# Six buffers for rounded weight halves and a ring of five weight rooms, in a hybrid decoder layer on eight cores

## The chip, the cores and the metric

The kernel runs on one Trainium2 chip, on all 8 cores at once. Each core owns 64 of the 512 positions and reads the whole set of weights. The metric is the device time of the slowest core in microseconds, the median over runs. Engines are named as in the profile: PE (TensorE; PEld is its weight load), DVE (VectorE), ACT (ScalarE), POOL (GpSimd), and SP, which here only issues transfers.

## The reference, cut to what matters

One layer: two recurrent head groups side by side (HGRN2 and GLA), an output projection, a squared-ReLU MLP and a gated embedding branch, all in float32, with S = 512 and D = 2048.

```python
u = rmsnorm(h, g_mix[l])
z = u @ w_in[l]                       # 2048 x 7184
hq, hf, hi, hg, gq, gk, gv, gr, ga = jnp.split(z, SPLIT_POINTS, axis=-1)
...
o_h = chunked_gated_recurrence(hq, k_h, hi, log_f)
o_g = chunked_gated_recurrence(cq * GLA_DK ** -0.5, ck, cv, log_alpha)
y = jnp.concatenate([y_h, y_g], axis=-1)      # both normed per head and gated
h = h + y @ w_out[l]                          # 2048 x 2048
m = rmsnorm(h, g_mlp[l]) @ w_up[l]            # 2048 x 8192
h = h + jnp.square(jax.nn.relu(m)) @ w_down[l]  # 8192 x 2048
gate = jax.nn.sigmoid(rmsnorm(h, g_ple[l]) @ w_pg[l])   # 2048 x 2048
h = h + gate * (p[l] @ w_pp[l])               # 256 x 2048
return rmsnorm(h, g_final)
```

## The kernel before, in words

**Blocks and halves.** Weights come from HBM in blocks of 128 x 2048 float32, which is 1024 KB each. The list `items` (223 entries, lines 343 to 368) holds all of them, and the four blocks of x, in the order of their transfers. In this text an item is named by its place in that list. Each weight block is used in two halves of 128 x 1024, and the halves are numbered by the order in which PE uses them, `hf` from 0 to 437. One half passes three engines: ACT rounds it into the buffer `w_hi` (`split_hi`, line 596), DVE subtracts the rounded part and writes the rest over the raw data (`split_lo`, line 982), and PE multiplies with both parts and then raises the semaphore `half_done`. So `w_hi` is held until PE is done with the half, and the room of the raw block is held until PE is done with both halves.

**Two parts of the program.** In the first part (halves 0 to 113) the input projection runs in seven pairs: a pair takes 4 + 4 blocks, one column block for all 512 positions (24 long matmuls to a half) and one for the core's own 64 positions (4 to a half), in turns. The chunked recurrence is woven in between by the functions `tasks`. The last pair is items 53 to 60 and halves 98 to 113; its even halves are the own ones (lines 1565, 1566), its odd ones the large ones (lines 1574 to 1576). In the second part the core works for its own 64 positions alone: w_out is items 61 to 76 (halves 114 to 145), w_up items 77 to 140, then w_down with w_pp in its midst, then w_pg up to item 222: 16 + 64 + 64 + 2 + 16 = 162 blocks.

**Stages.** `w_hi` has STAGES = 4 buffers of one half. ACT may round half `hf` when PE is done with half `hf - 4`:

```python
if hf >= STAGES:
    act.wait_ge(half_done, hf - STAGES + 1)        # line 590
```

**Rooms.** Blocks land in rooms of 8 KB a partition. RING = 6 of them (raw0 to raw5) serve weights alone. The others are tiles of the first part (u, t, z, V, kT and more) that are lent to the weights as soon as their last reader is done. A queue `order`, worked out while the program is built (lines 396 to 431), gives each item its room; `before[n]` is the item that had the room last. For the last pair and what follows it:

```python
if n == n_last + 6:                                  # item 59
    order.extendleft([ROOM_A + 1, ROOM_A])           # tiles 0 and 1 of u
if n == n_out:                                       # item 61, the first of w_out
    old = [slot_of[n_last + i] for i in range(6)]
    order = deque([old[0], old[1], ROOM_A + 2, old[2], ROOM_A + 3, old[3], ROOM_ZF, ROOM_Z, old[4], ROOM_T[0],
                   old[5], ROOM_H, ROOM_X, ROOM_T[1], ROOM_U_OWN, ROOM_A, ROOM_A + 1, ROOM_PP])
```

So w_out and w_up start in the rooms of the last pair's blocks, in the order in which these come free, between rooms lent by u and the others.

**Transfers.** SP goes through `items` in their order (line 452). Ahead of each it waits until the room is free, and then issues it at line 498. For a room that held a weight block the wait is

```python
sp.wait_ge(half_done, last_half[before[n]] + 1)      # line 462
```

and for a tile of u a count of halves of the last pair (line 468). Nothing that stands later in the list is issued while SP waits.

Of the kernel before, what the change touches and what calls it, by code (L numbers as in the profile page):

```python
# [97 lines left out]
HG_STEPS = (VALUE_STEPS, (2, 5, 8, 4, 7, 9, 11))  # L98
HG_SPACE = (3, 2)
FOLD_AT = {1: H_PAIR[2] + 5, 2: H_PAIR[3] + 5, 3: H_PAIR[4] + 5, 4: H_PAIR[5] + 6, 5: H_PAIR[6] + 3, 6: H_OUT + 3}  # L100
RING = 6
SCRATCH = 256
WARM = 26
STAGES = 4
PG_GROUPS = D // S

OUT_ORDER = (2, 3, 0, 1)
# [61 lines left out]
def build(nc, io):  # L169
    ctx = ExitStack()  # L170
    with ctx:
        def sb(name, shape, dt=F32):
            return ctx.enter_context(nc.sbuf_tensor(name, shape, dt))

        def sem(name):
            return ctx.enter_context(nc.semaphore(name))


        def next_address():
            return -(-nc.sbuf_base // 64) * 64  # L180
# [3 lines left out]
        ring_at = next_address()  # L184
        sb("ring", [P, RING, D])
        w_hi = sb("w_hi", [P, STAGES, HALF], F32R)
        u_own_at = next_address()
# [75 lines left out]
        small_landed, wa_landed, wa_zeroed = sem("small_landed"), sem("wa_landed"), sem("wa_zeroed")  # L263
        landed = [sem(f"landed{i}") for i in range(RING + 17)]
        last_landed = sem("last_landed")
# [118 lines left out]

        ROOM_T, ROOM_Z, ROOM_KT, ROOM_V, ROOM_A, ROOM_STAT = (RING, RING + 1), RING + 2, RING + 3, RING + 4, RING + 5, RING + 9
        ROOM_U_OWN, ROOM_CODES, ROOM_LEVELS, ROOM_PP, ROOM_ZF, ROOM_H, ROOM_X = range(ROOM_STAT + 1, ROOM_STAT + 8)

        u_tiles = {**{ROOM_A + g: g for g in range(UP_GROUPS)}, ROOM_ZF: 4, ROOM_H: 5, ROOM_X: 6, ROOM_PP: 7}
        room_at = [ring_at + i * D * 4 for i in range(RING)] + [t_at, t_at + D * 4, z_at, kT_at, V_at]
        room_at += [u_region + g * D * 4 for g in range(UP_GROUPS)]  # L390
# [3 lines left out]
        n_code, n_last, n_out = (list(first for first, _ in items).index(hf) for hf in (H_CODE, H_PAIR[-1], H_OUT))  # L394

        order = deque(list(range(RING)) + [ROOM_T[1], ROOM_STAT])
        slot_of, before, landed_at = [], [], []
        latest, landings = {}, [0] * len(rooms)
        for n, (first, _) in enumerate(items):
            if n == n_code:  # L400
                order.remove(ROOM_T[1])
                order.remove(ROOM_STAT)
            if n == n_last + 6:

                order.extendleft([ROOM_A + 1, ROOM_A])
            if n == n_out:

                old = [slot_of[n_last + i] for i in range(6)]
                order = deque([old[0], old[1], ROOM_A + 2, old[2], ROOM_A + 3, old[3], ROOM_ZF, ROOM_Z, old[4], ROOM_T[0],
                               old[5], ROOM_H, ROOM_X, ROOM_T[1], ROOM_U_OWN, ROOM_A, ROOM_A + 1, ROOM_PP])  # L410
            if n == n_out + 22:
                order.appendleft(ROOM_KT)
            if n == n_out + 25:
                order.extendleft([ROOM_CODES, ROOM_LEVELS, ROOM_V])
            while n >= n_out:
                if ROOM_A <= order[0] < ROOM_A + UP_GROUPS and first >= H_UP + 2 * KT * (order[0] - ROOM_A + 1) - 2:
                    order.popleft()
                elif order[0] == ROOM_PP and first >= H_DOWN or order[0] in (ROOM_ZF, ROOM_H, ROOM_X) and first >= H_UP:
                    order.popleft()
                else:  # L420
                    break
            slot = order.popleft()
            order.append(slot)
            slot_of.append(slot)
            before.append(latest.get(slot))
            landings[slot] += n > 2
            landed_at.append(16 * landings[slot])
            latest[slot] = n

        def raw_half(hf):  # L430
            n, part = place[hf]
            return rooms[slot_of[n]][:, part * HALF:(part + 1) * HALF]
# [5 lines left out]
        def landed_value(n, part=1):  # L438

            if part and n == len(items) - 1:  # L440
                return last_landed, 16
            if n == 2:
                return own_first_landed[part], 16
            return landed[slot_of[n]], landed_at[n]
# [5 lines left out]
        def _(sp):  # L450
            sp.dma_start(cols[:, :], io["cols"]).then_inc(cols_landed, 16)
            for n, (first, what) in enumerate(items):
                slot = slot_of[n]
                if before[n] is not None and (n < n_last or slot < RING or before[n] >= n_last):

# [119 lines left out]
        def _(act):  # L575
            act.preload_act_table_set("natural_log_exp_and_others")

            def split_hi(hf):
                if hf in (0, 2):
                    for i in range(2):  # L580
                        w = slice(i * S, (i + 1) * S)
                        if hf == 0:
                            x_hi(i)
                        act.wait_ge(w_first_landed[hf + i], 16)
                        act.activation(w_hi[:, hf % STAGES, w], raw_half(hf)[:, w], ACT.Copy)\
                            .then_inc(w_hi_ready if i else w_hi_first, 1)
                    return
                act.wait_ge(*landed_value(*place[hf]))
                if hf >= STAGES:
                    act.wait_ge(half_done, hf - STAGES + 1)  # L590
                if hf == H_ALL - 1:
                    for i in range(2):
                        w = slice(i * S, (i + 1) * S)
                        act.activation(w_hi[:, hf % STAGES, w], raw_half(hf)[:, w], ACT.Copy).then_inc(w_hi_ready, 1)
                    return
                act.activation(w_hi[:, hf % STAGES, :], raw_half(hf), ACT.Copy).then_inc(w_hi_ready, 1)  # L596

# [1296 lines left out]
def build_program():  # L1894
    nc = bass.Bass("TRN2", target_bir_lowering=False, dynamic_dma_scratch_size=SCRATCH)

    def given(name, shape):
        return nc.dram_tensor("in_" + name, shape, F32, kind="ExternalInput").ap()

    io = {  # L1900
        "xT": given("xT", (CHUNKS_OF, P, D)), "xT_own": given("xT_own", (P, KT, OWN)), "pT": given("pT", (P, 2, OWN)),
        "cols": given("cols", (P, N_COLS)), "const": given("const", (P, N_CONST)),
        "w_in": given("w_in", (IN_W // S, CHUNKS_OF, P, D)), "w_code": given("w_code", (P, D)),
        "w_gla_gate": given("w_gla_gate", (RANK, GLA_KW)),
        "w_out": given("w_out", (PG_GROUPS, CHUNKS_OF, P, D)), "w_up": given("w_up", (UP_GROUPS, KT, P, D)),
        "w_down": given("w_down", (PG_GROUPS, DOWN_CHUNKS, P, D)),
        "w_pg": given("w_pg", (PG_GROUPS, CHUNKS_OF, P, D)), "w_pp": given("w_pp", (1, PLE // P, P, D)),
        "out": nc.dram_tensor("out", (P, KT, OWN), F32, kind="ExternalOutput").ap(),
    }
    build(nc, io)  # L1910
    return nc
# [72 lines left out]
```

## Time and profile before

| | |
|---|---|
| runs | 932.98, 934.86, 994.2 us; median 934.86 us |
| the profiled execution, its own time | 936.62 us |
| its span on the slowest core (core 0) | 934.9 us |
| spans of the 8 cores | 928.8 to 934.9 us |
| busy: PE, DVE, ACT, POOL | 840.7, 724.2, 604.0, 85.7 us |
| bytes read from HBM by the core | 234.96 MB |

The span runs from the first to the last instruction of one core; the own time of that execution is 1.7 us longer. All rows below are of core 0, with times from the start of its span. A busy PE is not a PE at its peak, since its matmuls are pipelined and their ends are modelled.

### The profile page before, as it was taken

The page shows a single profiled execution, that of the slowest core. Times are in us where ns is not written, and L with a number is a line of the kernel's source. Part 1 is how long each engine was busy: PE and PEld are TensorE (multiplying, and loading weights), DVE is VectorE, ACT ScalarE, POOL GpSimd, SP SyncE. Part 2 cuts the span into 40 slices and gives each one's busy share as a digit, 9 for nine tenths or more (in the row PEclk, how much of TensorE's full clock was granted, in tenths as well). Part 3 has the DMA queues.
Part 4 walks back from the last instruction along what each step waited for, and adds up shares of the span by engine and source line. Part 5 has one row for each costly group of instructions (what it writes and reads, how often), then busy time and mean ns, then how long its engine had stood idle before and what let it go on. Part 6 is the DMA issues. An engine that isn't in the chain of part 4 may idle for free.

```text
span 934.9 us, 12754 instructions; the slowest of 8 cores (928.8 to 934.9 us)
## 1 busy us (share of the span) xinstructions
PE 840.7 (90%) x3784; PEld 631.2 (68%) x3784; DVE 724.2 (77%) x844; ACT 604.0 (65%) x773; POOL 85.7 (9%) x92
## 2 busy tenths in 40 slices
PE   9999999999999999999788899998999777777784
PEld 6888778888878888887766565656566445444552
DVE  4757988866766645577599999999998777777895
ACT  6634665635556543575477888898986666666683
POOL 0000232400000033003300000000000000000033
PEclk9999999999999999999999999999999999999998
DMA  8945434434443433499999999999999999999980
GB/s 272 331 144 180 136 135 136 148 125 147 136 167 109 162 136 135 137 309 327 342 335 340 332 340 342 339 335 339 340 338 338 340 338 336 346 337 338 341 280 25
DMA packets 34259, 236.31 MB, mean 253 GB/s; under 512 B 3824, under 2 KB 4080, under 8 KB 6160
## 3 DMA queue, kind: packets, MB, share of 16 engines
q1 hardware_dynamic: 34048, 234.98, 74.8%
q8 instruction: 32, 0.52, 0.2%
q10 hardware_dynamic: 144, 0.52, 0.2%
q14 instruction: 35, 0.29, 0.1%
HBM read 234.96 MB, written 0.52 MB: 252 GB/s over the span
## 4 chain that ended last, share of the span: by engine, by line
PE 46%; DVE 12%; DMA 12%; SPq 10%; issue 10%; ACT 6%; POOL 1%; DVEq 0%; ACTq 0%; POOLq 0%
SPq L498 10%; DVE lo L982 8%; DMA raw<-in_w_down 7%; PE ps L1579 7%; PE ps L1581 6%; PE ps L1580 6%; ACT w_hi L596 4%; DMA raw<-in_w_pg 4%; PE ps L1574 3%; PE ps L1576 3%; PE ps L1575 3%; PE ps L1565 2%; PE ps L1566 2%; PE ps L1752 2%; PE ps L1786 2%
## 5 line engine op out<-in xcount | busy, mean ns | idle before, releaser
L982 DVE TENSOR_TENSOR lo<-raw,w_hi 128x1024 fp32r<-128x1024 f32 x433 | 521.7, 1243 | 124.9 <-ACT w_hi L596 122.7
L596 ACT ACTIVATE w_hi<-raw 128x1024 fp32r<-128x1024 f32 x435 | 443.0, 1052 | 119.7 <-DMA raw<-in_w_down 47.1
L1786 PE MATMUL ps<-w_hi,a_stat 128*128 128x512 f32 x256 | 109.6, 428 | 40.9 <-DVE lo L982 40.9
L1579 PE MATMUL ps<-u,w_hi 128*128 128x512 f32 x320 | 128.0, 400 | 3.9 <-DVE lo L982 3.5
L1581 PE MATMUL ps<-u,lo 128*128 128x512 f32 x320 | 125.5, 392 | 0.0
L1580 PE MATMUL ps<-u,w_hi 128*128 128x512 f32 x320 | 125.4, 392 | 0.0
L1752 PE MATMUL ps<-w_hi,x_stat 128*128 128x512 f32 x256 | 110.4, 431 | 13.7 <-DVE lo L982 11.8
L1786 PEld LDWEIGHTS ps<-w_hi,a_stat 128*128 128x128 f32 x256 | 47.9, 187 | 89.8 <-issue 83.8
L1753 PE MATMUL ps<-lo,x_stat 128*128 128x512 f32 x256 | 102.1, 399 | 0.0
L1787 PE MATMUL ps<-lo,a_stat 128*128 128x512 f32 x256 | 100.6, 393 | 0.0
L1752 PEld LDWEIGHTS ps<-w_hi,x_stat 128*128 128x128 f32 x256 | 49.0, 192 | 58.4 <-issue 51.7
L1786 PE MATMUL ps<-w_hi,x_stat 128*128 128x512 f32 x128 | 56.3, 440 | 20.5 <-DVE lo L982 19.0
L1579 PEld LDWEIGHTS ps<-u,w_hi 128*128 128x128 f32 x320 | 60.4, 189 | 19.1 <-issue 7.0
L1581 PEld LDWEIGHTS ps<-u,lo 128*128 128x128 f32 x320 | 60.5, 189 | 13.1
L1580 PEld LDWEIGHTS ps<-u,w_hi 128*128 128x128 f32 x320 | 60.6, 189 | 12.8 <-issue 0.5
L1753 PEld LDWEIGHTS ps<-lo,x_stat 128*128 128x128 f32 x256 | 49.2, 192 | 6.7
L1787 PEld LDWEIGHTS ps<-lo,a_stat 128*128 128x128 f32 x256 | 48.2, 188 | 6.0
L1787 PE MATMUL ps<-lo,x_stat 128*128 128x512 f32 x128 | 51.5, 403 | 0.0
L1574 PE MATMUL ps<-w_hi,u 128*128 128x512 f32 x128 | 50.5, 395 | 0.8 <-DVE lo L982 0.7
L1786 PEld LDWEIGHTS ps<-w_hi,x_stat 128*128 128x128 f32 x128 | 24.9, 195 | 37.5 <-issue 33.8
L1576 PE MATMUL ps<-w_hi,u 128*128 128x512 f32 x128 | 49.9, 390 | 0.0
L1575 PE MATMUL ps<-lo,u 128*128 128x512 f32 x128 | 49.9, 390 | 0.0
(222 smaller groups left out, 1023.7 us busy)
## 6 DMA issues: line engine op xcount, KB each, us to landing
raw<-in_w_up SPq DMA_DIRECT2D x64, 1024.0 KB, 18.8
raw<-in_w_down SPq DMA_DIRECT2D x64, 1024.0 KB, 33.3
raw<-in_w_in SPq DMA_DIRECT2D x54, 1024.0 KB, 5.9
raw<-in_w_out SPq DMA_DIRECT2D x16, 1024.0 KB, 12.5
raw<-in_w_pg SPq DMA_DIRECT2D x15, 1024.0 KB, 33.8
raw<-in_xT SPq DMA_DIRECT2D x3, 1024.0 KB, 17.7
raw<-in_w_pp SPq DMA_DIRECT2D x2, 1024.0 KB, 29.0
raw<-in_xT SPq DMA_DIRECT2D x4, 256.0 KB, 6.4
```

The costliest lines, as they stand in the source:

```text
L498: sp.dma_start(dst, src).then_inc(landed[slot], 16)
L596: act.activation(w_hi[:, hf % STAGES, :], raw_half(hf), ACT.Copy).then_inc(w_hi_ready, 1)
L982: v.tensor_tensor(lo_half(hf), raw, hi.bitcast(F32), ALU.subtract).then_inc(w_lo_ready, 1)
L1574: pe.matmul(out, u[:, k, 0, tok], hi[:, w], start=first, stop=False)
L1575: pe.matmul(out, u[:, k, 0, tok], lo[:, w], start=False, stop=False)
L1579: pe.matmul(out, hi[:, w], u[:, k, 0, :], start=first, stop=False)
L1580: pe.matmul(out, hi[:, w], u[:, k, 1, :], start=False, stop=False)
L1581: mm = pe.matmul(out, lo[:, w], u[:, k, 0, :], start=False, stop=last)
L1752: pe.matmul(out, stat, hi[:, w], start=first, stop=False)
L1753: mm = pe.matmul(out, stat, lo[:, w], start=False, stop=last)
L1786: pe.matmul(ps[:, bank, :], stat[:, k + i, :], hi[:, w], start=k + i == first, stop=False)
L1787: mm = pe.matmul(ps[:, bank, :], stat[:, k + i, :], lo[:, w], start=False, stop=k + i == last)
```

## The change

`w_hi` gets six buffers in place of four, and the ring five rooms in place of six. Two buffers of a half take what one room took, so the memory stays the same. The list that hands the rooms on to w_out names five old rooms in place of six.

```diff
-RING = 6
+RING = 5
...
-STAGES = 4
+STAGES = 6
...
             if n == n_out:
-                old = [slot_of[n_last + i] for i in range(6)]
+                old = [slot_of[n_last + i] for i in range(5)]
                 order = deque([old[0], old[1], ROOM_A + 2, old[2], ROOM_A + 3, old[3], ROOM_ZF, ROOM_Z, old[4], ROOM_T[0],
-                               old[5], ROOM_H, ROOM_X, ROOM_T[1], ROOM_U_OWN, ROOM_A, ROOM_A + 1, ROOM_PP])
+                               ROOM_H, ROOM_X, ROOM_T[1], ROOM_U_OWN, ROOM_A, ROOM_A + 1, ROOM_PP])
```

On SP, the loads of the last pair and the first ones of w_out (items 54 to 63) stand as follows in the kernel before. A name as raw3_55 is room 3; raw0 to raw5 are the ring, raw11 to raw13 are tiles of u.

```order
L498 DMA raw4_56<-in_w_in 128x2048 [waits half_done]
L498 DMA raw5_57<-in_w_in 128x2048 [waits half_done]
L498 DMA raw0_52<-in_w_in 128x2048 [waits half_done]
L498 DMA raw1_53<-in_w_in 128x2048 [waits half_done]
L498 DMA raw2_54<-in_w_in 128x2048 [waits half_done]
L498 DMA raw11_63<-in_w_in 128x2048 [waits half_done]
L498 DMA raw12_64<-in_w_in 128x2048 [waits half_done]
L498 DMA raw3_55<-in_w_out 128x2048 [waits half_done]
L498 DMA raw4_56<-in_w_out 128x2048 [waits half_done]
L498 DMA raw13_65<-in_w_out 128x2048 [waits half_done]
```

Ahead of these rows item 53 went into raw3, so the first load of w_out takes the room of the pair's first block, whose last half is half 100. In the changed kernel the same ten rows on SP are these; raw0 to raw4 are the ring, raw10 to raw12 the tiles of u.

```order
L498 DMA raw2_54<-in_w_in 128x2048 [waits half_done]
L498 DMA raw3_55<-in_w_in 128x2048 [waits half_done]
L498 DMA raw4_56<-in_w_in 128x2048 [waits half_done]
L498 DMA raw0_52<-in_w_in 128x2048 [waits half_done]
L498 DMA raw1_53<-in_w_in 128x2048 [waits half_done]
L498 DMA raw10_62<-in_w_in 128x2048 [waits half_done]
L498 DMA raw11_63<-in_w_in 128x2048 [waits half_done]
L498 DMA raw1_53<-in_w_out 128x2048 [waits half_done]
L498 DMA raw2_54<-in_w_out 128x2048 [waits half_done]
L498 DMA raw12_64<-in_w_out 128x2048 [waits half_done]
```

Here item 53 went into raw1, and item 58, the pair's sixth block, into raw1 again, since the ring is round by then. The first load of w_out (item 61) takes raw1 once more, and so waits for half 109, the last half of item 58. In the kernel before it is the eleventh load of w_out (item 71, room raw2) that waits for half 109.

On ACT, the transfer of x_own (the core's own columns of x, into the tile kl) stands at a place that counts the stages (line 934). In w_out, before, it follows the rounding of halves 120 and 121 (room raw5):

```order
L596 ACTIVATE w_hi<-raw5_57 128x1024 [waits landed5,half_done] x2
L630 ACTIVATE gate_e<-gate_z 128x256 [waits b7_free]
L632 ACTIVATE gate_e<-gate_e 128x256 [waits gate_act]
L634 ACTIVATE gate_e<-gate_e 128x256 [waits gate_act]
L936 DMA kl<-in_xT_own 128x1024 [waits b6_full]
L596 ACTIVATE w_hi<-raw14_66 128x1024 [waits landed14,half_done] x2
L752 ACTIVATE state<-ps 128x512 [waits b7_full,b6_full]
```

In the changed kernel, ACT at the same place (halves 120 and 121 are in raw3 now, 122 and 123 in raw13):

```order
L596 ACTIVATE w_hi<-raw3_55 128x1024 [waits landed3,half_done] x2
L630 ACTIVATE gate_e<-gate_z 128x256 [waits b7_free]
L632 ACTIVATE gate_e<-gate_e 128x256 [waits gate_act]
L634 ACTIVATE gate_e<-gate_e 128x256 [waits gate_act]
L596 ACTIVATE w_hi<-raw13_65 128x1024 [waits landed13,half_done] x2
L752 ACTIVATE state<-ps 128x512 [waits b7_full,b6_full]
L936 DMA kl<-in_xT_own 128x1024 [waits b6_full]
```

The transfer moved behind the rounding of two more halves and behind the evacuation of the last state (L752).

## Rows read from the trace of the kernel before

**Rows 1.** Spans and granted clock of all cores: the slowest one.

```profile
core 0: 934.9 us, clock 0.986
```

**Rows 2.** The span in 40 slices of 23.4 us: DMA in tenths, and GB/s.

```profile
DMA  8945434434443433499999999999999999999980
GB/s 272 331 144 180 136 135 136 148 125 147 136 167 109 162 136 135 137 309 327 342 335 340 332 340 342 339 335 339 340 338 338 340 338 336 346 337 338 341 280 25
```

**Rows 3.** Busy time by stage: length, engines' busy us, clock, DMA share, GB/s.

```profile
core 0: us, PE busy (x) PEld busy (x) DVE busy (x) ACT busy (x) POOL busy (x), PEclk, DMA share, GB/s
396.00:426.00 30.00, 29.49 (x144) 24.48 (x144) 23.72 (x44) 19.44 (x34) 0.00 (x0) 1.00 0.93 300
440.00:500.00 60.00, 49.52 (x254) 39.97 (x253) 47.12 (x56) 39.58 (x56) 10.29 (x12) 0.94 1.00 339
580.00:706.00 126.00, 116.44 (x483) 76.85 (x482) 122.00 (x117) 108.45 (x116) 0.00 (x0) 1.00 1.00 338
706.00:870.00 164.00, 126.54 (x488) 79.32 (x486) 128.01 (x117) 108.77 (x115) 0.00 (x0) 1.00 1.00 339
```

**Rows 4.** PE's waits on DVE, 0 to 426 us: total us, times, longest.

```profile
PE ps L1579 <- DVE lo L982: 3.5, 3, 1.6
PE ps L1574 <- DVE lo L982: 0.7, 2, 0.5
PE ps L1579 <- DVE lo L963: 0.3, 1, 0.3
```

**Rows 5.** ACT's waits ahead of rounding, 440 to 706 us, then 706 to 914 us.

```profile
ACT w_hi L596 <- PE ps L1753: 16.4, 18, 2.1
...
ACT w_hi L596 <- DMA raw<-in_w_down: 46.6, 46, 2.4
ACT w_hi L596 <- DMA raw<-in_w_pg: 6.6, 8, 1.5
```

**Rows 6.** Line 498 by short windows: issue of items 60, 61, 77, with time to landing.

```profile
L498 SPq DMA_DIRECT2D raw<-in_w_in x1: 327/327/327, 395.6 to 395.6; - x1
DMA to landing us min/median/max: 6.6/6.6/6.6
...
L498 SPq DMA_DIRECT2D raw<-in_w_out x1: 384/384/384, 396.0 to 396.0; - x1
DMA to landing us min/median/max: 11.1/11.1/11.1
...
L498 SPq DMA_DIRECT2D raw<-in_w_up x1: 328/328/328, 439.2 to 439.2; - x1
DMA to landing us min/median/max: 19.8/19.8/19.8
```

**Rows 7.** Line 496, the last half block: its issue and time to landing.

```profile
L496 SPq DMA_DIRECT2D raw<-in_w_pg x1: 3311/3311/3311, 884.7 to 884.7; - x1
DMA to landing us min/median/max: 28.7/28.7/28.7
```

**Rows 8.** PE at 425 us: start, us; then line 498 in 396 to 426 us.

```profile
424.99 0.39 PE L1576 MATMUL ps<-w_hi,u 128*128 128x512 f32 x1
425.57 0.48 PE L1565 MATMUL ps<-w_hi,u_own 128*128 128x512 f32 x1
...
L498 SPq DMA_DIRECT2D raw<-in_w_out x11: 327/328/566, 396.0 to 425.5; - x11
```

**Rows 9.** Tile w_hi, 495 to 706 us: ns min/median/max, first and last start.

```profile
L1752 PE MATMUL ps<-w_hi,x_stat x256: 387/397/774, 502.0 to 669.7; 128*128 128x512 f32 x128
L596 ACT ACTIVATE w_hi<-raw x158: 1037/1059/1069, 494.0 to 704.1; 128x1024 fp32r<-128x1024 f32 x158
```

**Rows 10.** Loads of w_in: SP's timeline from 60 us; then KB and median to landing.

```profile
71.44 324.51 SPq L498 DMA_DIRECT2D raw<-in_w_in  x45
...
raw<-in_w_in SPq DMA_DIRECT2D x54, 1024.0 KB, 5.9
```

## The prediction, made before the changed kernel ran

> **What bounds the kernel now.** I read the slices of the page first [rows 2]. DMA is far from full in slices 2 to 16 (109 to 180 GB/s, 3 to 5 tenths) and at 9 tenths from slice 17, 397 us, to slice 37. The reader is to see a step: ahead of it SP lacks rooms, behind it the transfers never rest. The busy times by stage say the same [rows 3]: DMA's share is 0.93 in 396 to 426 us and 1.00 afterwards, at 338 to 339 GB/s. PE has 29.49 us of work in the 30 us up to 426, so up to there PE is the bound.
>
> Behind the step DVE looks like a bound too: 122.00 of 126 us in 580 to 706 [rows 3]. The waits settle it [rows 5]. In 440 to 706 us ACT waits ahead of a rounding for PE (16.4 us), and no transfer is among its large waits; in 706 to 914 us it waits for landings, 46.6 + 6.6 us. So the weights run ahead of the engines at first, the engines catch up at about 700 us, and from there each half is used as soon as it lands. The end therefore hangs on the last landing: 884.7 + 28.7 = 913.4 us [rows 7], and 934.9 - 913.4 = 21.5 us of last halves and final norm follow it [rows 1, 7].
>
> The last landing in turn is set by when the unbroken stream of transfers begins. Items 61 to 222 are 162 blocks of 1.0486 MB, 169.9 MB. Item 61, the first of w_out, is issued at 396.04 us and lands 11.1 us later, at 407.1; item 77 at 439.2 + 19.8 = 459.0 [rows 6]. From item 61 to 77 a block takes (459.0 - 407.1) / 16 = 3.24 us, from 77 to 222 (913.4 - 459.0) / 145 = 3.134 us. Whatever holds item 61 back holds back the end, unless the stream makes up for it.
>
> **The change, part by part.** *The first load of w_out.* This is the edit that counts, and the diff hides it. With six rooms, items 53 to 58 of the last pair fill the ring, and item 61 gets the room of item 53, free when half 100 is done. With five, item 58 already takes the room of item 53 a second time, and `old[0]` still names that room. Item 61 then waits for half 109, the sixth of the eight large halves of the last pair. Its end is in the trace: L1576 at 424.99 + 0.39 = 425.4 us; and the eleventh load of w_out, which waits for just this half in the kernel before, goes out at 425.5 [rows 8]. Eleven loads go out from 396.0 to 425.5 there, ten of which will now stand behind the first, since SP takes its list in order. That it does so shows in item 61 itself: it goes out 0.4 us behind item 60, which waited until 395.6 for a tile of u [rows 6].
>
> So between item 60 and 425.5 us nothing is issued, about 30 us. When SP goes on, the rooms of items 62 to 71 are free and the queue fills at once. The first block of a burst, item 60, took 6.6 us to land [rows 6]; item 61 then lands at 425.4 + 6.6 = 432.0, 24.9 us later than before. If it took the 11.1 us of item 61 itself, it would be 436.5, 29.4 us later. The 161 blocks behind it follow at the pace of the rows. With 3.24 us for the first 16 and 3.134 for the rest, the last landing shifts by the same 24.9 us; with 3.134 us for all, by 24.9 - 16 x 0.106 = 23.2 us. I take the middle, 24.0, as the queue is deeper than before in those 16 blocks. A count of bytes agrees: in 396 to 426 us 30 x 300 = 9.0 MB moved [rows 3], 1.05 of it item 60; the other 7.95 MB at 339 GB/s are 23.5 us.
>
> *Does the stream make up for it?* Not by finding more rooms: it is full already. Not by engines that wait less, as they wait for it. But the lead over the engines shrinks. Item 77 landed at 459.0 and PE began w_up at 502.0 [rows 9], a lead of 43 us. Now about 19 are left, so w_out and the start of w_up run as before. ACT rounds 158 halves in 494.0 to 704.1 us, 1.34 us each [rows 9], so a block takes 2.68 us against 3.134 of the stream. A lead of 19 us is used up after 19 / 0.45 = 42 blocks, near 610 us instead of 700. Then the engines wait for landings to the end, and the tail of 21.5 us stands.
>
> *One room fewer elsewhere.* In the first part 45 loads of w_in go out in 324.5 us, 7.2 us apart [rows 10], 3.6 us per half. A load now waits for the item five back, whose last half lies seven to nine halves ahead of its own first one; at issue at least six halves, 22 us, remain until PE needs it, and it lands in 5.9 us [rows 10]. Cost: 0. At the start one load fewer is free to go at once, but the queue still holds earlier blocks when it is released; I take 0, at most 2 us. From w_out on, one of some twenty rooms is gone, with a queue that is 20 us deep [rows 6]: 0. If that cover went, each block without a room would cost its 3.1 us.
>
> *Six stages.* ACT may round two halves further ahead. What this can remove ahead of 425 us are PE's waits for the rest part: 3.5 + 0.7 + 0.3 = 4.5 us [rows 4]; none of these waits is long (1.6 us at most). Every us gained there brings half 109, and so item 61, forward. I take 2 us, from 0 to 4.5. The 16.4 us that ACT waits for PE in 440 to 706 us [rows 5] may go as well, but only bring the engines sooner to the point where they wait for landings: 0. ACT's transfer of x_own moves two halves on in ACT's list, behind L752; DVE adds it some twenty halves later, so 0. At the end ACT may round earlier, while DVE closes the last halves as before; 0, from -1 to 1 us.
>
> *Sum.* 24.0 - 2 = 22.0 us on a span of 934.9. The execution's own time, 936.6, becomes 958.6. The median of the runs shown, 934.86, lies 1.8 us below that execution, so the forecast is 934.9 + 22.0 = 957 us, 2.4% slower. The bounds of its terms give 23.2 - 4.5 - 1 = 17.7 us (952.6) to 29.4 + 2 + 1 = 32.4 us (967).
>
> **The rivals.**
>
> *The lead swallows the stop (not slower).* The 43 us of lead at item 77 exceed the 24 us lost. If DVE, with 122.00 of 126 us busy [rows 3], and not the stream set the end, the shift would vanish inside the lead and the six stages would show their gain: 934.9 - 4.5 to 934.9, 930 to 935 us. It decides if the engines still have a lead over 24 us at the end. Against it: ACT waits for landings in 54 places after 706 us [rows 5], so the lead before is nil there.
>
> *The stream goes faster when its queue is deeper.* With up to ten loads in the queue at once from 426 us, the rate could rise. The highest slice is 346 GB/s [rows 2]; at that rate throughout, 169.9 MB take 491 us in place of 501 at 339, 10 us are given back and the time is 934.9 + 22 - 10 = 947 us. Against it: the rate is 339 in 440 to 500 and 339 in 706 to 870 us, with queues of different depth [rows 3]. The Trainium skill (HBM Reference, Specifications (TRN2)) puts the share of a core at about 358 GB/s while both cores of a pair stream. By that figure the 169.9 MB would take an estimated 475 us, all of the loss would come back, and the time would be about 930 us. No slice here reaches it.
>
> *Only one room is lost.* If the wait of item 61 ended early, as it would had the ring's rooms been handed on in the order in which they come free, one block less would lie ready: 3.1 - 2 us, 936 us. For it speaks that the rooms of the ten loads behind item 61 are free by 425.5 us without any change [rows 8]; against it, that SP passes none of them ahead of item 61.
>
> *The first part starves as well.* If the margin of 22 us on the loads of w_in were smaller than I think, PE would wait in each pair; 2 us in each of five pairs make 10 us on top: 967 us. Against it: no wait of PE's in the first part is longer than 1.6 us on this path [rows 4].
>
> **How the numbers follow.** The forecast gets 0.80, the first two rivals 0.06 each, one room 0.03, starving 0.05. A change of 2% (18.7 us, 953.6 us), about what a measurement of this kernel tells from no change, lies inside the forecast's own range near its lower end; I give 0.06 of its 0.80 to that side. Slower: 0.74 + 0.05 = 0.79. Within 2%: 0.06 + 0.06 + 0.03 and 0.04 of the first rival, 0.19. Faster by over 2% needs 916 us, which no case reaches; the 0.02 that is left of the first rival stands for it. The range goes from 949 to 965 us: it cuts the slowest landing, reaches below the forecast's bounds towards a somewhat faster stream, and leaves about 2 in 10 outside.
>
> **What would show each step right or wrong.** Right: the slice at 397 us falls from 309 to well under 100 GB/s, and full rate starts near 430 us; SP has one wait of about 30 us, ended by L1576; the first load of w_out goes out at 421 to 426 us and the last landing is near 936; ACT starts to wait for landings of w_up, which it hardly did before; the time between last landing and end stays near 21.5 us. Wrong: a first load of w_out near 396 us (the wait isn't what I read), a last landing that moved by less than 15 us after a stop of 30 (the stream is elastic), an end that stayed while the landings moved (the lead), or PE waits in the first part well above 4.5 us (starving).

## The result and the profile after

The changed kernel takes 958.6 us (median of four runs, 957.59 to 958.96); its ratio to the kernel before is 1.0249, 95% interval 1.0229 to 1.027. In a second series of runs the same kernel came out at 1.0278 (1.0262 to 1.0294). The forecast was 957 us. Ratios leave out executions in which a die ran slow, such as the 994.2 us in the table of before, and where that happened to a profile its rows are of core 0, on an undisturbed die.

The rows below are of core 6, the slowest one of the profiled execution (span 955.8 us). Half 109 ends at 423.9 us here and at 425.4 on core 0 before. That is a spread between cores: it ends at 423.5 to 424.9 us on the eight cores of this execution, and at 423.8 to 425.4 on those of before. So where 1.5 us matter, times are told from the end of half 109.

First the slices of the page, 23.9 us each: DMA in tenths, then GB/s.

```profile
DMA  9845343333424334319999999999999999999980
GB/s 276 278 132 176 133 163 138 141 134 131 156 112 174 132 133 176 133 51 320 344 345 336 338 342 345 329 346 345 346 328 345 342 343 333 345 348 336 337 304 23
```

Slice 17, which opened the stream before [rows 2], now holds 51 GB/s, and the stream begins one slice later. The busy times by stage of the changed kernel say the same (columns as in [rows 3]).

```profile
396.00:426.00 30.00, 29.49 (x142) 24.32 (x141) 23.70 (x44) 20.58 (x36) 0.00 (x0) 1.00 0.10 36
440.00:500.00 60.00, 51.99 (x252) 42.73 (x252) 46.20 (x55) 38.99 (x56) 9.36 (x11) 0.89 0.99 342
580.00:706.00 126.00, 102.57 (x425) 68.06 (x424) 106.21 (x100) 90.55 (x99) 0.00 (x0) 0.99 1.00 339
706.00:870.00 164.00, 126.52 (x486) 79.20 (x484) 130.43 (x120) 110.69 (x118) 0.00 (x0) 1.00 1.00 343
```

In 396 to 426 us DMA fell from 0.93 to 0.10, while PE did the same 29.49 us of work. In 580 to 706 us DVE fell from 122.00 to 106.21 us: the engines wait there now. What held the transfers is SP's longest wait. These are SP's waits in 378 to 440 us of the changed kernel: line, what ended them, total us, times, longest.

```profile
SPq L462 <- PE ps L1576: 29.4, 1, 29.4
SPq L468 <- PE ps L1576: 8.2, 1, 8.2
SPq L462 <- PE ps L1566: 7.8, 1, 7.8
```

One wait of 29.4 us at the line that waits for a ring room, ended by the last matmul of a large half. PE's timeline at that point (start, us) shows which, and line 498 by short windows (items 60, 61 and 77, then the last half block at line 496) shows what goes out behind it.

```profile
423.53 0.39 PE L1576 MATMUL ps<-w_hi,u 128*128 128x512 f32 x1
424.12 0.48 PE L1565 MATMUL ps<-w_hi,u_own 128*128 128x512 f32 x1
```

```profile
L498 SPq DMA_DIRECT2D raw<-in_w_in x1: 328/328/328, 394.2 to 394.2; - x1
...
DMA to landing us min/median/max: 6.1/6.1/6.1
L498 SPq DMA_DIRECT2D raw<-in_w_out x1: 328/328/328, 424.0 to 424.0; - x1
...
DMA to landing us min/median/max: 6.6/6.6/6.6
L498 SPq DMA_DIRECT2D raw<-in_w_up x1: 2886/2886/2886, 449.1 to 449.1; - x1
...
DMA to landing us min/median/max: 34.4/34.4/34.4
L496 SPq DMA_DIRECT2D raw<-in_w_pg x1: 2175/2175/2175, 905.1 to 905.1; - x1
...
DMA to landing us min/median/max: 27.7/27.7/27.7
```

Item 61 goes out at 424.0 us, as half 109 ends (423.53 + 0.39 = 423.9), and lands 6.6 us later, at 430.6. Told from the end of half 109 that is 6.7 us behind it, where it was 425.4 - 407.1 = 18.3 us ahead of it [rows 6, 8]: 25.0 us lost on the two cores shown. On the eight cores it is 18 to 22 us ahead before and 5 to 7 us behind in the changed kernel; between the medians of the cores the loss is 25.9 us. Item 77 lands at 449.1 + 34.4 = 483.5 us and the last half block at 905.1 + 27.7 = 932.8; from the one to the other a block takes (932.8 - 483.5) / 145 = 3.099 us, against 3.134 before [rows 6, 7]. The span ends 23.0 us behind the last landing, 21.5 before; on the eight cores this tail is 20.8 to 23.0 us, and 20.5 to 22.5 before.

The lead of the engines shows in ACT's waits for landings ahead of rounding; the changed kernel in 440 to 706 us and then in 706 to 934 us:

```profile
ACT w_hi L596 <- DMA raw<-in_w_up: 28.1, 28, 2.1
...
ACT w_hi L596 <- DMA raw<-in_w_down: 6.9, 8, 1.5
...
ACT w_hi L596 <- DMA raw<-in_w_down: 53.5, 52, 2.1
ACT w_hi L596 <- DMA raw<-in_w_pg: 6.7, 6, 2.9
```

Before, ACT waited for PE in the first of these stretches [rows 5]; now it waits 28 times for w_up, and the first of these waits falls in 565 to 575 us.

In the first part the two additional stages show at ACT. In the kernel before, ACT waits in 0 to 426 us for PE to free a buffer of `w_hi`, most of all for these matmuls (total us, times, longest):

```profile
ACT w_hi L596 <- PE ps L1581: 24.9, 12, 4.5
```

In the changed kernel no such wait is left in 0 to 426 us. But DVE waits for ACT as before: the first row is of the kernel before, the second of the changed one.

```profile
DVE lo L982 <- ACT w_hi L596: 61.2, 38, 6.5
...
DVE lo L982 <- ACT w_hi L596: 60.6, 37, 6.8
```

PE, the bound of this part, gains nothing by it. Its waits for DVE in 0 to 426 us of the changed kernel:

```profile
PE ps L1579 <- DVE lo L982: 3.5, 3, 1.6
...
PE ps L1574 <- DVE lo L982: 0.7, 2, 0.5
```

These are the very numbers of before [rows 4], but for the 0.3 us at the start.

### The profile page after: what moved, and what is told of

Read it like the earlier page. It is cut to its first block, busy times and chain, and to the rows that moved or that the text cites. A ratio compares the mean times of both kernels' runs of the same rounds, so it can differ in the third digit from the quotient of the medians.

```text
span 955.8 us, 12753 instructions; the slowest of 8 cores (950.2 to 955.8 us)
## 1 busy us (share of the span) xinstructions
PE 844.7 (88%) x3784; PEld 634.4 (66%) x3784; DVE 727.1 (76%) x844; ACT 597.7 (63%) x773; POOL 85.4 (9%) x92
## 4 chain that ended last, share of the span: by engine, by line
PE 40%; DMA 26%; SPq 12%; DVE 9%; ACT 6%; issue 6%; POOL 1%; DVEq 0%; ACTq 0%; POOLq 0%
SPq L498 11%; DMA raw<-in_w_down 10%; DMA raw<-in_w_up 7%; PE ps L1579 6%; PE ps L1581 6%; PE ps L1580 6%; DVE lo L982 5%; ACT w_hi L596 4%; DMA raw<-in_w_pg 4%; DMA raw<-in_w_pp 3%; PE ps L1574 3%; PE ps L1576 2%; PE ps L1575 2%; PE ps L1565 2%; PE ps L1566 2%
## 5 line engine op out<-in xcount | busy, mean ns | idle before, releaser
L596 ACT ACTIVATE w_hi<-raw 128x1024 fp32r<-128x1024 f32 x435 | 437.1, 1049 | 112.6 <-DMA raw<-in_w_down 60.5
L1752 PE MATMUL ps<-w_hi,x_stat 128*128 128x512 f32 x256 | 110.6, 432 | 27.7 <-DVE lo L982 25.4
L1786 PEld LDWEIGHTS ps<-w_hi,x_stat 128*128 128x128 f32 x128 | 25.6, 200 | 34.6 <-issue 30.8
```

The costliest lines, as they stand in the source:

```text
L1752: pe.matmul(out, stat, hi[:, w], start=first, stop=False)
L1786: pe.matmul(ps[:, bank, :], stat[:, k + i, :], hi[:, w], start=k + i == first, stop=False)
```

## The experiments

The theory: SP's wait for half 109 ahead of item 61 makes the whole loss, since what follows is one unbroken stream of transfers that ends the program. The rivals: five rooms cost time all through, six stages cost or gain time, or the lead of the engines takes part of the wait up.

**Rooms handed on in another order.** Five rooms and six stages stay; the first room named for w_out is that of item 54, and the one that is free last comes tenth.

```diff
-                old = [slot_of[n_last + i] for i in range(5)]
-                order = deque([old[0], old[1], ROOM_A + 2, old[2], ROOM_A + 3, old[3], ROOM_ZF, ROOM_Z, old[4], ROOM_T[0],
-                               ROOM_H, ROOM_X, ROOM_T[1], ROOM_U_OWN, ROOM_A, ROOM_A + 1, ROOM_PP])
+                old = [slot_of[n_last + i] for i in range(1, 6)]
+                order = deque([old[0], ROOM_A + 2, old[1], ROOM_A + 3, old[2], ROOM_ZF, ROOM_Z, old[3], ROOM_T[0],
+                               old[4], ROOM_H, ROOM_X, ROOM_T[1], ROOM_U_OWN, ROOM_A, ROOM_A + 1, ROOM_PP])
```

> Five rooms and six stages as in the changed kernel; only the order in which the last pair's rooms are handed on to w_out differs: item 61 takes the room of item 54 (half 101), and the room of item 58 (half 109) comes tenth. If the wait of item 61 for half 109 makes the loss, its issue goes back to about 395 us and the loss shrinks to the one block that no longer lies ready, 3.1 us: 936 to 940 us, ratio 1.000 to 1.005. If the loss comes from having five rooms for weights all through (a shallower queue in the second part), it stays: 955 to 960 us. If six stages do harm of their own, something in between.

Measured: ratio 1.0052 (1.0033 to 1.007), at the upper edge of what was expected. The slices of this kernel's page, GB/s:

```profile
GB/s 272 293 135 180 135 140 135 175 131 141 135 135 135 135 165 130 194 275 304 344 337 341 342 332 344 344 340 333 336 344 337 338 339 339 341 341 339 343 272 26
```

Slice 17 is back at 275 GB/s. Four fifths of the loss are gone with five rooms and six stages in place, so neither of them makes the bulk of it.

**The wait alone.** The kernel before, six rooms and four stages, with one wait more in SP's loop (for half 109, ahead of item 61):

```diff
                 slot = slot_of[n]
+                if n == n_out:
+                    sp.wait_ge(half_done, H_OUT - 4)
```

> The kernel before with six rooms and four stages, and one wait more: SP waits for half 109 ahead of item 61, though the room of item 61 is free. If the wait alone makes the loss, it comes out as slow as the changed kernel: 955 to 961 us, ratio 1.021 to 1.027, with nothing issued on SP from 396 to 425 us. If the lead of the engines or a faster stream made up for the wait, and the loss came from rooms or stages, it stays within 5 us of before.

Measured: ratio 1.0279 (1.0258 to 1.0299), the loss of the changed kernel in full and a little over what was expected. Busy time by stage on core 0:

```profile
396.00:426.00 30.00, 29.49 (x142) 24.28 (x142) 23.65 (x44) 20.52 (x35) 0.00 (x0) 1.00 0.10 36
```

The same 36 GB/s in the same 30 us as in the changed kernel.

**Half of the wait.** As the last one, with `H_OUT - 8` for `H_OUT - 4`, which is half 105.

> The kernel before with one wait more: SP waits for half 105 (411.0 us) ahead of item 61, so that 15 of the 30 us are lost. If the stream is pushed as a whole, item 61 lands near 411.0 + 6.6 = 417.6 us, 10.5 us later, of which the rooms that lag behind in 396 to 433 us give back up to 3: 942 to 946 us, ratio 1.007 to 1.011. If the loss were simply the wait's share of the full wait's 23 us, 947 us; if the lead of the engines took it up, no change.

Measured: ratio 1.0114 (1.009 to 1.0137), just above what was expected. Line 500 of this kernel (its line 498 is moved down by two) in 396 to 411.5 us on its slowest core:

```profile
L500 SPq DMA_DIRECT2D raw<-in_w_out x4: 328/382/1336, 409.7 to 411.1; - x4
```

So the loss grows with the length of the wait: its first half, 396 to about 410 us, costs 0.0114 x 935 = 10.7 us, and the whole of it 0.0279 x 935 = 26.1 us. That the first half costs less than the second fits what each of them holds back: the kernel before moved 265 GB/s in 396 to 411 us, and 335 GB/s in 411 to 426.

**Four stages with the changed rooms.** `STAGES = 4` in the changed kernel, run twice, the second time beside the changed kernel itself on one chip.

> The changed kernel with four stages in place of six (five rooms, the changed list). If six stages give nothing, as PE's unchanged waits ahead of 424 us in the changed kernel say, it comes out like the changed kernel: 956 to 961 us, ratio 1.022 to 1.027. If they give the 2 us that the prediction took, 960 to 962 us; if they cost time in the second part, under 955 us.

Measured: 1.0278 (1.0261 to 1.0295). That is 0.3% above the first ratio of the changed kernel, as if six stages did gain their 2 us; but the intervals still touch, and the two come from two series of runs; hence the pair on one chip.

> The changed kernel itself, beside its four-stage form on one chip. 957 to 960 us, ratio 1.023 to 1.027. If six stages gain something, it is 2 to 3 us faster than the four-stage form; if they gain nothing, the two are equal within 1.5 us.

> The changed kernel with four stages, beside the changed kernel on one chip. Half 109 ended at the same time in both traces, so the first part cannot tell them apart. If the 0.3% between their first ratios was the chip, this one is within 1.5 us of the changed kernel; if six stages help in the second part, it is again 2 to 3 us slower.

Measured: 1.0278 (1.0262 to 1.0294) with six stages, 1.0273 (1.0251 to 1.0295) with four. The stages make no difference that these intervals can tell, and the 0.3% was not theirs. PE's waits for DVE in 0 to 426 us with four stages, core 0:

```profile
PE ps L1579 <- DVE lo L982: 3.1, 3, 1.6
...
PE ps L1579 <- DVE lo L963: 0.8, 1, 0.8
PE ps L1574 <- DVE lo L982: 0.5, 1, 0.5
```

4.4 us in all, as with six (4.2) and before (4.5). On the eight cores it is 3.3 to 5.6 us with four stages, 2.9 to 4.6 with six and 3.6 to 4.7 before.

**Three stages.** The kernel before with `STAGES = 3` and its six rooms.

> The kernel before with three stages in place of four and six rooms. If the number of stages does not bind in either part (why six gave nothing ahead of 424 us), no change within 3 us. If four is just enough, PE waits for the rounding in the first part, a us or two in each of the 48 couples of halves: 20 to 80 us slower, and the whole stream of transfers moves with it.

Measured: 1.0095 (1.0068 to 1.0122). Neither expectation held: it does cost, but less than 20 us, and not in the first part. The stages of this kernel on core 0, and then ACT's largest wait in 440 to 706 us:

```profile
440.00:500.00 60.00, 50.36 (x234) 39.45 (x234) 42.94 (x51) 36.34 (x49) 10.35 (x11) 0.89 1.00 342
500.00:580.00 80.00, 64.76 (x258) 43.68 (x258) 68.70 (x74) 58.10 (x66) 0.00 (x0) 0.96 0.91 300
580.00:706.00 126.00, 109.33 (x442) 70.68 (x442) 114.60 (x106) 100.52 (x106) 0.00 (x0) 1.00 1.00 342
```

```profile
ACT w_hi L596 <- PE ps L1753: 36.1, 43, 2.8
```

ACT waits for PE twice as long as with four [rows 5]. In 500 to 580 us the engines use blocks too slowly, rooms come free late (SP waits there 68.6 us for rooms, for 22 loads), and the stream itself has a hole: DMA 0.91, 300 GB/s. 80 us x (342 - 300) / 342 = 9.8 us, about the loss of 9 us. So a stage can matter in this kernel, by way of the rooms. With five rooms the fifth and sixth no longer do; with six rooms, more than four stages were not run.

**The price of one room.** Rooms handed on as in the first experiment, with four stages and with six, on one chip.

> Five rooms, four stages, and the last pair's rooms handed on in the order in which they come free. If one room is worth one block of the stream and the stages nothing, as the theory has it, 3 to 5 us over before, ratio 1.003 to 1.006, like the form with six stages. If six stages hid part of the price of the room there, it is 2 us or more above that form (over 1.008).

> Five rooms, six stages, rooms handed on in the order in which they come free, beside its four-stage form on one chip: 3 to 5 us over before, ratio 1.003 to 1.006. The block that no longer lies ready is worth 3.1 us by the pace of the stream; a ratio over 1.006 would mean that the room costs again later.

Measured: 1.0033 (1.0021 to 1.0045) and 1.0041 (1.0028 to 1.0054), 3.1 and 3.8 us. One room fewer costs about one block of the stream (3.1 us), and that before w_up starts: item 77 lands 34.1 to 36.3 us behind the end of half 109 on the cores of these two profiles and of the first experiment's, where it was 30.8 to 33.6 before, and from there to the last landing a block takes no longer than before (3.125 to 3.133 us in the medians of the cores, 3.135 before).

**A block more ahead of the stream.** The kernel before, where items 60 and 61 swap rooms, so that item 60 need not wait for a tile of u:

```diff
             if n == n_last + 6:
-                order.extendleft([ROOM_A + 1, ROOM_A])
+                order.appendleft(ROOM_A)
...
-                order = deque([old[0], old[1], ROOM_A + 2, old[2], ROOM_A + 3, old[3], ROOM_ZF, ROOM_Z, old[4], ROOM_T[0],
-                               old[5], ROOM_H, ROOM_X, ROOM_T[1], ROOM_U_OWN, ROOM_A, ROOM_A + 1, ROOM_PP])
+                order = deque([ROOM_A + 1, old[1], ROOM_A + 2, old[2], ROOM_A + 3, old[3], ROOM_ZF, ROOM_Z, old[4], ROOM_T[0],
+                               old[5], ROOM_H, ROOM_X, ROOM_T[1], ROOM_U_OWN, ROOM_A, old[0], ROOM_PP])
```

> The kernel before (six rooms, four stages); only items 60 and 61 swap rooms: item 60 takes the ring room that is free at half 100 (386.5 us), item 61 the second tile of u (395.6 us). If the last landing hangs on how many blocks are fetched before the stream starts, one block more is fetched in the gap at 391 to 396 us, and the time falls by up to 3.1 us: 931 to 935 us, ratio 0.9965 to 0.999. If the stream's start doesn't set the end, no change.

Measured: ratio 1.0001 (0.9986 to 1.0016), a miss: the case that the expectation kept for a stream whose start doesn't set the end. Busy time by stage of this kernel, and then the first of these stretches in the kernel before:

```profile
386.00:396.00 10.00, 10.00 (x65) 8.95 (x64) 4.59 (x8) 5.53 (x8) 0.00 (x0) 1.00 0.56 214
396.00:426.00 30.00, 29.49 (x142) 24.32 (x141) 23.77 (x43) 20.20 (x34) 0.00 (x0) 1.00 0.81 279
426.00:440.00 14.00, 13.54 (x68) 11.22 (x66) 9.28 (x14) 8.38 (x17) 7.01 (x7) 1.00 0.98 312
```

```profile
386.00:396.00 10.00, 10.00 (x66) 8.96 (x64) 3.89 (x6) 6.06 (x9) 0.00 (x0) 1.00 0.33 107
```

The block does come early: 214 GB/s for 107, 1.07 MB more. But in 396 to 426 us the rooms and not the transfers set the pace (DMA 0.81 here, 0.93 before [rows 3]), and 30 us x (300 - 279) GB/s = 0.6 MB of it are lost again there. By item 77 nothing of it is left: it lands 31.2 to 32.4 us behind the end of half 109 on the cores of this kernel, and 30.8 to 33.6 before. So the start sets the end when a wait moves all loads that follow, as above, and not when one block is fetched early. No version faster than the kernel before was found.

## Why the prediction was right, and where it was not

*The wait of item 61: right.* It was read from the room names and priced at an issue at 425.4 us and 24.9 us at the landing; measured from the end of half 109 it is 25.0 on the cores shown, and 25.9 between the medians of the cores. The wait alone, put into the kernel before, gives the whole loss, and taking it out of the changed kernel gives it back but for one block.

*The stream passes the wait on: right, but the pace was mis-sized.* The forecast let the pace of the rows stand, less 0.9 us (at most 1.7) for the first 16 blocks. Those gave nothing back: from item 61 to 77 a block took (483.5 - 430.6) / 16 = 3.31 us for 3.24, 1.0 us more in all. Behind item 77 it took 3.099 for 3.134 us: 145 x 0.035 = 5.1 us given back. Together 4.1 us came back where 0.9 was allowed for.

A part of this has a cause in the trace. The transfer of x_own, which ACT issues, lands at 460.0 + 10.9 = 470.9 us before, behind item 77, and at 465.0 + 11.0 = 476.0 us in the changed kernel, ahead of it. Its 512 KB are an estimated 1.5 us of the stream at 339 GB/s, and they have moved from one side of item 77 to the other. The rest stays open. In the five profiles with the whole wait, whatever their rooms and stages, the medians of the cores lie at 3.095 to 3.112 us a block behind item 77; in the five without it (half of the wait and three stages left aside) they lie at 3.118 to 3.135. The transfer of x_own makes up 1.5 / 145 = 0.01 us of that difference, and what remains is no more than profiles of one group differ among themselves.

*Six stages gain 2 us: wrong.* The step that failed is "I take 2 us, from 0 to 4.5" for PE's waits in the first part. They stayed as they were, and on one chip six stages and four are equal. The 1.5 us by which half 109 ends earlier on the core shown are the spread between cores, and with four stages item 61 goes out at 424.0 us on core 0 too. The stages did take away what they can take away, ACT's waits for a free buffer; but DVE waited for ACT as long as before, and PE for DVE.

*The sum: near, in part by luck.* Between the spans of the two cores shown, 25.0 us came from the wait, 4.1 were given back by the stream, the tail took 1.5 us more, and half 109 ended 1.5 us earlier: 20.9 us, where 22.0 were forecast. The last two are within the spread of the cores. The misses pull opposite ways: the stream gave back 3.2 us more than allowed for, and the stages gave nothing where 2 us were taken. The median of the runs rose by 958.6 - 934.9 = 23.7 us.

*The lead is used up near 610 us: too late.* PE begins w_up at 501.1 us, as this row of tile w_hi in the changed kernel shows, so 501.1 - 483.5 = 17.6 us of lead were left, near the forecast's 19. But it is ACT that waits for landings, and ACT rounds the first half of w_up at 494.5 us, 11 us behind the landing. At the forecast's own 0.45 us a block that lead lasts 24 blocks, which ACT rounds in 24 x 2.68 = 64 us: to about 560 us. ACT's waits for w_up begin in 565 to 575 us.

```profile
L1752 PE MATMUL ps<-w_hi,x_stat x256: 387/397/774, 501.1 to 683.1; 128*128 128x512 f32 x128
```

It changes nothing in the sum, as the engines did not hold the stream back after that (DMA 1.00 in 580 to 870 us).

*The rivals.* The lead did not swallow the stop. The stream became no faster than 348 GB/s in any slice: the share of about 358 GB/s that the Trainium skill names (HBM Reference, Specifications (TRN2)) was not reached. The stretches from 440 to 870 us that are shown stayed at 339 to 343 GB/s. One room by itself is worth 3.1 to 4.9 us, as that rival had it (3.1). The first part did not starve with five rooms: PE is busy for 419.92 of its first 426 us, 419.65 before, and its waits for DVE did not grow.

## What to carry to other kernels

Where one engine issues all transfers in a fixed order, a list of buffers is also a list of waits: when a ring gets shorter, check which entry each name now stands for, as one name that moved from the first block to the sixth cost about 23 us here and nothing in the diff says so. Before paying memory for a deeper stage, follow the waits that it can remove to the engine that is the bound; here ACT's waits for a buffer went, DVE's waits for ACT stayed, and PE gained nothing. In a program that ends with one saturated stream, price an edit by what it does to the bytes that are moved when the stream begins, and expect nothing from it while buffers rather than bandwidth set the pace.

## What the runs showed of the hardware that was not expected

Issuing a load took longer when many were under way. Line 498 in 500 to 640 us of the changed kernel, and in 500 to 580 us of the kernel before (ns min/median/max of the issue, then us to landing):

```profile
L498 SPq DMA_DIRECT2D raw<-in_w_up x47: 327/2354/8491, 500.0 to 638.9; - x47
...
DMA to landing us min/median/max: 31.4/33.6/37.5
```

```profile
L498 SPq DMA_DIRECT2D raw<-in_w_up x27: 327/328/328, 506.1 to 578.3; - x27
...
DMA to landing us min/median/max: 10.1/16.7/20.6
```

Loads that land 10.1 to 20.6 us after their issue took SP 0.33 us each; those that land 31.4 to 37.5 us after took 2.4 us at the median. No load of these waits longer than 37.5 us, some twelve blocks at 3.1 us. In this stretch of the changed kernel SP waits for rooms in only 18.0 of 140 us, in that of the kernel before in 70.1 of 80. So here the issuing itself, not the rooms, seems to hold the next load back, which would also be why a room fewer costs nothing there; that was not tested.
